# Latent attention: the products of the first four query heads placed ahead of the key/value latents' transposes, and the sixth weight unit split earlier

**Trace summary.** How to read it: one execution, slowest core, us unless ns; L and a number is a source line. 1 busy time by engine, 2 the same in 40 slices (tenths; PEclk the granted TensorE clock), 3 DMA queues, 4 the chain that set the end, 5 groups by cost and what they waited for, 6 DMA issues and landing times.

```text
span 1576.0 us, 20702 instructions
## 1 busy us (share of the span) xinstructions
PE 1552.0 (98%) x8588; PEld 1338.8 (85%) x8588; DVE 1059.1 (67%) x1293; ACT 771.5 (49%) x917; POOL 22.4 (1%) x83
## 2 busy tenths in 40 slices
PE   8999999999999999999999999999999999999998
PEld 7988888899888888888898888888888898888886
DVE  7867567768666666655777665576555868865556
ACT  5735444557354444545455354454454465444543
POOL 2000000000000000000000000000000000000000
PEclk9999999999999999999999999999999999999999
DMA  9456554643465656555463655547555572475561
GB/s 268 134 185 208 191 191 160 223 162 124 160 214 187 189 185 213 187 189 193 163 204 134 214 187 190 193 151 240 188 187 187 158 214 94 133 241 187 187 189 52
DMA packets 198357, 285.98 MB, mean 181 GB/s; under 512 B 9199, under 2 KB 166967, under 8 KB 198263
## 3 DMA queue, kind: packets, MB, share of 16 engines
q1 hardware_dynamic: 194663, 272.19, 52.9%
q0 software_dynamic: 3456, 11.94, 2.3%
q10 hardware_dynamic: 144, 0.52, 0.1%
HBM read 283.58 MB, written 1.05 MB: 181 GB/s over the span
## 4 chain that ended last, share of the span: by engine, by line
PE 88%; DVE 6%; ACT 3%; DMA 1%; issue 1%; SPq 0%; DVEq 0%; ACTq 0%
PE ps L432 44%; PE ps L461 25%; PE ps L465 13%; PE ps L484 2%; DVE wlo L293 2%; ACT whi L288 2%; DMA raw<-in_mla_w_dkv 1%; DMA raw<-in_w_in_mlstm 1%; PE ps L1638 1%; PE ps L1950 0%; DVE x L560 0%; PE ps L1442 0%; DVE res L553 0%; DVE stats L538 0%; DVE xt L523 0%
## 5 line engine op out<-in xcount | busy, mean ns | idle before, releaser
L293 DVE TENSOR_TENSOR wlo<-raw,whi 128x2048 fp32r<-128x2048 f32 (+2 forms) x257 | 573.5, 2260 | 228.3 <-ACT whi L288 227.7
L288 ACT ACTIVATE whi<-raw 128x2048 fp32r<-128x2048 f32 (+3 forms) x260 | 480.4, 1882 | 16.8 <-DMA raw<-in_w_in_mlstm 4.7
L432 PE MATMUL ps<-whi,yt 128*128 128x512 f32 (+1 forms) x1472 | 461.2, 387 | 0.5 <-DVE wlo L293 0.5
L461 PE MATMUL ps<-xt,whi 128*128 128x512 f32 x1728 | 431.7, 392 | 0.0
L461 PEld LDWEIGHTS ps<-xt,whi 128*128 128x128 f32 x1728 | 314.5, 189 | 58.4
L432 PEld LDWEIGHTS ps<-whi,yt 128*128 128x128 f32 x1472 | 275.0, 188 | 54.7 <-DVE wlo L293 0.9
L432 PE MATMUL ps<-wlo,yt 128*128 128x512 f32 (+1 forms) x736 | 284.0, 386 | 0.0
L465 PEld LDWEIGHTS ps<-xt,wlo 128*128 128x128 f32 x1728 | 235.8, 191 | 16.8
L465 PE MATMUL ps<-xt,wlo 128*128 128x256 f32 x1728 | 241.0, 283 | 0.0
L432 PE MATMUL ps<-whi,xt 128*128 128x512 f32 (+4 forms) x778 | 219.5, 360 | 4.9 <-DVE xt L523 2.0
L771 ACT ACTIVATE arena<-ps 128x512 f32<-128x512 f32 x108 | 64.1, 594 | 280.4 <-PE ps L465 280.4
(11 more groups left out here) (241 smaller groups left out, 938.3 us busy)
## 6 DMA issues: line engine op xcount, KB each, us to landing
raw<-in_ffn_w_up SPq DMA_DIRECT2D x76, 1024.0 KB, 5.3
raw<-in_ffn_w_down SPq DMA_DIRECT2D x76, 1024.0 KB, 4.9
raw<-in_ffn_w_gate SPq DMA_DIRECT2D x44, 1024.0 KB, 5.3
raw<-in_diff_w_qkv SPq DMA_DIRECT2D x12, 1024.0 KB, 5.1
raw<-in_w_in_conv SPq DMA_DIRECT2D x10, 1024.0 KB, 5.7
raw<-in_w_out SPq DMA_DIRECT2D x8, 1024.0 KB, 4.8
raw<-in_w_in_mlstm SPq DMA_DIRECT2D x7, 1024.0 KB, 7.9
raw<-in_w_in_mlstm SPq DMA_DIRECT2D x8, 768.0 KB, 4.2
```

The costliest lines, as they stand in the source:

```text
L288: nc.scalar.activation(whi[:, u.slot, 0:u.size], raw[:, u.slot, 0:u.size], ACT.Copy).then_inc(w_hi[u.slot], 1)
L293: nc.vector.tensor_tensor(wlo[:, u.slot, 0:u.size], raw[:, u.slot, 0:u.size], whi[:, u.slot, 0:u.size].bitcast(F32), ALU.subtract).then_in ...
L432: m = nc.tensor.matmul(out_, p, q, start=first and n == 0, stop=last and n == 2, skip_group_check=True)
L461: nc.tensor.matmul(o.rearrange("p (a n) -> p a n", a=2), parts[c][0], xt2[:, :, c, :], start=c == 0, stop=False, skip_group_check=True)
```

**Timings so far.**

- median of 3 runs: 1577.73 us (1575.59 to 1578.07)
- profiled execution: its time, its span: 1577.84 us, 1576.0 us
- busy share of the span: TensorE, VectorE, ScalarE: 98%, 67%, 49%
- chain that ended last: TensorE, VectorE, ScalarE: 88%, 6%, 3%
- 20 to 40 us: TensorE, VectorE, ScalarE busy: 16.77, 18.66, 10.85 of 20 us
- 40 to 60 us: TensorE, VectorE, ScalarE busy: 19.64, 16.15, 17.86 of 20 us

**Task.**

```python
def _mla(x, positions, w_dq, q_norm, w_uq, w_dkv, kv_norm, w_ukv, w_o):
    b, s, _ = x.shape
    h = MLA_HEADS                                   # 8
    cq = _rmsnorm(x @ w_dq, q_norm)                 # query latents, 384 wide
    q = (cq @ w_uq).reshape(b, s, h, MLA_NOPE + MLA_ROPE)      # 128 + 64 a head
    q = jnp.concatenate([q[..., :MLA_NOPE], _rope(q[..., MLA_NOPE:], positions, MLA_ROPE_THETA)], axis=-1)
    ckv = x @ w_dkv                                 # 256 + 64 wide
    c_kv = _rmsnorm(ckv[..., :MLA_KV_LORA], kv_norm)
    k_pe = _rope(ckv[..., None, MLA_KV_LORA:], positions, MLA_ROPE_THETA)
    kv = (c_kv @ w_ukv).reshape(b, s, h, MLA_NOPE + MLA_V)
    k = jnp.concatenate([kv[..., :MLA_NOPE], jnp.broadcast_to(k_pe, (b, s, h, MLA_ROPE))], axis=-1)
    v = kv[..., MLA_NOPE:]
    ...
    return o.reshape(b, s, h * MLA_V) @ w_o
```

**Change tried.** TensorE multiplies qn0 into banks 4 and 5 before it waits for the key/value latents and turns them, and qn1 into banks 2 and 3 behind that (before, both came behind, in banks 2, 3 and 4, 5). ScalarE makes the high parts of the key/value latents behind the two copies of qn0's products and behind the split of kn. VectorE splits the sixth unit (qn0) ahead of the rotation tables instead of behind the key/value latents. The wait ahead of the second half of the keys' products, which write banks 2 and 3, is for four copies instead of two.

```diff
@@ mla_tensor
             m.then_inc(w_done[qp.slot], 1)
-            pe.wait_ge(par_c, 2)
-            turn_latents(range(QC, LC), TT)
-            for u, bank in ((qn0, 2), (qn1, 4)):
+            for u, bank in ((qn0, 4), (qn1, 2)):
+                if u is qn1:
+                    pe.wait_ge(par_c, 2)
+                    turn_latents(range(QC, LC), TT)
                 wait_split(pe, u)
                 for h in range(4):
                     for c in range(QC):
@@
             for h in range(H1):
                 if h == 4:
-                    pe.wait_ge(m_copied, 2)
+                    pe.wait_ge(m_copied, 4)
@@ mla_scalar
-            latent_highs(range(QC, LC))
             split.after(dkv[1])
-            for u, bank, dst in ((qn0, 2, mla_qn[:, 0:4]), (qn1, 4, mla_qn[:, 4:8]),
+            for u, bank, dst in ((qn0, 4, mla_qn[:, 0:4]), (qn1, 2, mla_qn[:, 4:8]),
                                  (kn, 6, mla_kn[:, 0:4]), (kn, 2, mla_kn[:, 4:8])):
                 wait_done(act, u)
@@
+                if u is qn0:
+                    latent_highs(range(QC, LC))
                 if u is not kn:
                     split.after(u, 5 if u is qn1 else AHEAD)
@@ mla_vector
             split.after(dq[0])
             lows(range(QC), (2, 2, 3))
+            split.after(dq[1])
             tables_vector(dve, link)
             lambda_vector(dve, link)
             roots(TT, KVL)
```

**Outcome.** About level: a run takes 0.19% less time than it did.

| | before | after |
|---|---|---|
| median of 20 runs | 1577.20 us | 1573.99 us |
| ratio of the runs, 95% interval | | 0.9981 [0.9974, 0.9987] |
| profiled execution: span | 1576.0 us | 1572.6 us |
| granted clock, mean of that execution | 0.998 | 0.999 |
| 20 to 40 us: TensorE busy | 16.77 us | 19.43 us |

The account below looks back on a forecast made before the run. TensorE was taken to bound the kernel, busy 98% of the span; VectorE's 4.5 us of possible advance, less 1.0 us waiting and 0.2 us gaps, kept 3.3 us: 1577.7 - 3.3 = 1574.4 us, range 1572.9 to 1577.0.

Parts of the forecast that it names:

- TensorE, by itself, saves some 4.2 us: Latent attention: TensorE saves 2.6 us of idling and 1.9 us of half clock, less about 0.3 us given back.
- 2.6 us of idling: TensorE's stall between the first query unit's last product and the sixth unit's first, busy 1.07 of 3.69 us.
- 1.9 us of half clock: Behind the stall, the sixth unit's 36 products take 6.08 us at clock 0.50, against 4.2 us at full clock.
- both halves are needed: Early low parts let the sixth unit's products follow at once and cover VectorE's latents, which come 1.75 us later.
- TensorE gives back about 0.3 us: Ahead of the seventh unit, TensorE waits about 0.3 us for that unit's low parts.
- VectorE waits 1.0 us for high parts: ScalarE copies first (1.09 us), then makes highs (0.84 us); VectorE, free at 37.05 us, waits until about 38.0 us.
- VectorE's queue decides what is kept: From 37.05 us to the third head's scores, VectorE's idle time less new waits and gaps leaves 3.3 us kept.
- its limit for VectorE: To the third head's scores VectorE, busy 21.38 of 25.86 us, can come forward by at most 4.5 us.
- The feared way to slower: Late ScalarE weights leave 2.3 us; a stall before the seventh unit costs 3.6 us: 1579.0 us; slower by over 0.2%: 0.05.

**Why the prediction was right.**

The forecast was 1574.4 us, 3.3 us faster; the kernel took 1573.99 us against 1577.20 us, 3.2 us faster (ratio 0.9981, 0.9974 to 0.9987). The main cause: TensorE no longer stands still while VectorE prepares the key/value latents. Before, it was busy for 1.07 of 3.69 us between the last product of the first query unit and the first of the sixth unit; now, with the sixth unit's products in the gap, it is busy for all 3.69 us, and the half clock that followed the stall in that execution is gone: from 36 to 40 us the granted clock is 1.00, here and in two more profiles of kernels with the same order and the same early split.

Point by point:

- That TensorE, by itself, saves some 4.2 us: the sum held. Counted from the first product of the rotated queries, TensorE's transposes of the rotated queries start 4.25 us earlier (25.94 us before, 21.69 us after). The size of its two large terms did not hold, and the errors cancelled. The forecast had 2.6 us of idling and 1.9 us of half clock. Measured, the first product of the sixth unit starts 3.83 us earlier (8.04 and 4.21 us), and the transposes, now in one go, take 0.82 us of that back (1.07 us before), so the idling gave 3.0 us; its 36 products, from the first start to the next instruction's, went from 5.91 to 4.31 us, so the half clock gave 1.6 us. Less the wait of 0.25 us this makes 4.4 us at the seventh unit's first product, of which 4.25 us are left at the transposes of the rotated queries.
- That both halves are needed: held. The forecast reasoned that the early low parts let the products follow at once, and the products cover the latents, which come later for it. With the early split alone the kernel took 1578.59 us against 1578.11 us (ratio 1.0005, 0.9996 to 1.0014); with the new order and banks alone 1580.26 us (ratio 1.0011, 1.0002 to 1.002), VectorE waiting 7.07 us for ScalarE's high parts. The kernel is faster only with both.
- That TensorE gives back about 0.3 us waiting for the seventh unit's low parts: held, 0.25 us.
- That VectorE waits 1.0 us for high parts which ScalarE now makes behind the copies of the sixth unit's products: held, 1.04 us.
- That VectorE's queue decides what is kept: held. Counted from the same product, the mask of the fifth attention head's scores, on VectorE, came 3.74 us earlier, less than TensorE's 4.25. With one low part (2.2 us) taken out of VectorE's queue ahead of the attention, that mask came 0.61 us earlier still. With 2.1 us put into the queue it came 2.99 us later, and the changed kernel took 1577.19 us and lost its gain (ratio to the kernel before 0.9999, 0.9989 to 1.0009); 0.9 of the 2.99 us came on top, as TensorE then waited 2.37 us for low parts instead of 0.27 and the granted clock behind that was 0.50. But the same 2.1 us in the kernel before left the time alone (ratio 0.9995, 0.9986 to 1.0005). Of the 4.48 us in which VectorE was free between the seventh unit's low parts and the third head's scores, 1.34 us are left, 1.04 us of them the new wait. The stretch as a whole is 25.86 - 22.25 = 3.61 us shorter, 0.3 us more than forecast, because the same 29 operations are busy for 0.47 us less in sum (21.38 and 20.91 us). They are no faster one by one: a low part takes 2.29 us in both, a copy of values 0.69 and 0.68 us. But operations that follow each other without a wait overlap in the trace, two such copies taking 1.28 us together, and the waits that kept them apart before are gone. The forecast counted waits only.
- That half clock behind the stall costs 1.9 us, in every execution: the step that was off. In the profiled execution of the kernel before, 36 products took 6.08 us at a granted clock that was 0.50 (1.2 GHz) for a part of them. With the stall filled by products that nothing uses, they took 4.55 us from the same start, and the kernel 1576.35 us against 1578.11 us (ratio 0.9992, 0.9983 to 1.0): by the profiles the clock is worth 1.5 us, not 1.9. And it does not seem to fall each time: in the kernel before with 2.1 us more on VectorE, all of it behind the stall, the same stall was followed by a clock of 1.00, the 36 products took 4.60 us, and the fifth head's mask came 1.54 us earlier than in the kernel before. An execution of the kernel before in which the clock holds should then gain only 3.74 - 1.54 = 2.2 us from the change; this is worked out from two profiles, no such execution of the kernel before itself was profiled. The measured 3.2 us then lies between the two, as it would if the kernel before had executions of both kinds; how many of each was not measured. The forecast took one execution's clock for all. That it came out at 3.3 us is in part luck: it took no account of executions in which less may be to gain, and its limit for VectorE was 0.3 us too low.

The Trainium skill, "TensorE: Matmul & The Clock Gate", Part 1, says that the number of matrix products at half clock at a kernel's start varies from run to run of the same kernel. What varies in this case is the mean granted clock of whole executions: of 19 executions of the kernel before on one chip, the three with a mean granted clock of 0.999 had a median of 1575.97 us, the seven with 0.997 one of 1578.34 us. Where in the kernel the clock fell in them, a mean does not say.

The feared way to slower, late weights on ScalarE that push its copies and high parts back and a stall that halves the clock once more, did not come: ScalarE stood idle for 5.29 us ahead of the copies, and the clock was 1.00 from 36 to 38 us.

**What to carry to other kernels.**

When an engine waits for a slow preparation, look for work of its own that is ready and writes elsewhere, and check that what this work needs is made ahead of the preparation: the new order alone made this kernel slower, the earlier operand alone brought nothing, both together 3.2 us. Then ask which queue is next: sum its idle time between the change and the place where the engines meet again, take off the waits that the new order makes, and that is about what can be kept: here 4.48 us less 1.04, or 3.4 us, where the stretch became 3.61 us shorter. A stall of TensorE can cost more than its length (1.5 us of half clock here), and that cost, seen in one profile, may be there in some executions only, so look at the granted clock in more than one.

**What the runs showed of the hardware.**

- The same stall of TensorE (3.7 us with 1.07 us of transposes in it) was followed by a granted clock of 0.50 in an execution of the kernel before and of 1.00 in one of the same kernel with more work on VectorE behind the stall; the 36 products took 6.08 and 4.60 us. With no transposes in the stall (the new order and banks without the early split) the mean clock within it was 0.76, from 31.90 to 35.58 us, and 0.50 from 36 to 38 us.
- Where the clock fell in the stall itself, it did not always come back early. With the early split alone it was 0.65 in the mean from 34 to 36 us, 0.50 from 36 to 38 us and 1.00 from 38 to 40 us; the 36 products took 5.21 us, so they started later than before and ended at about the same place. With the new order and banks alone it was 0.50 from 34 to 40 us, and the 36 products took 6.81 us.
- A wait of TensorE of 2.37 us, in the changed kernel with more work on VectorE, was followed by 0.50 from 52 to 54 us; with it, 2.1 us more work on another engine made the fifth head 2.99 us later.
